# Weight-chunk copies asked for two releases ahead, and an ordering function with an account of all transfers and a preference per stream and tile

### What does this kernel compute?

```python
x = LN1(ALPHA*x + swiglu_half(x, ffn1_w_gu, ffn1_w_down))     # 1024 -> 2*2816 -> 1024
q, k, v, gu, gv = split(x @ w_in)                             # 1024 -> 2560
A = diff_attention(q, k, v)       # 4 heads, two maps, ALiBi, chunk-causal
G = gelu(gu) * (tril(W_s) @ LN(gelu(gv)) + b)                 # 128-position chunks
x = LN2(ALPHA*x + concat(A, G) @ w_out)
x = LN3(ALPHA*x + cross_attention(x, mem_k, mem_v, wq, wo))   # 256 memory tokens
x = LN4(ALPHA*x + swiglu_half(x, ffn2_w_gu, ffn2_w_down))
```

### What does the change do?

SyncE counts the releases it has walked over (`turns`). At each one, `copy_out` asks for every copy of a chunk not yet asked for, up to the chunk that stands `AHEAD` - 1 = 1 place behind the turn's own in the plan, instead of the released chunk alone. Everything else in the device code of the engines is as it was. The ordering function gets a queue (`other`, `serve`) in which transfers that are not weights take time (`MB` us for a megabyte) from the same account as the chunks, start values for the first loads, a hold on the release of a chunk that is being copied out (`HELD`), and, for the one preference of 0.15 us for the mid stream, a table of preferences by stream and tile (`BONUS`). The order of units on all engines is what comes out of it.

```diff
+AHEAD = 2
-SOON = 0.15
+SOONS = (0.0,) * 9
+BONUS = {
+    "mid": (0.2, 0.15, 0, 0.15, 0.1, 0.05, 0.05, 0.6, 0.15),
+    "norm": (0, 0.05, 0.1, 0.15, 0.4, 0.3, 0.2, 0.3, 0),
+    "head": (0.4, 0, 0.15, 0.2, 0.2, 0.4, 0.05, 0.4, 0.1),
+    "gate": (0, 0.3, 0, 0, 0, 0, 0.3, 0, 0.4),
+    "smp": (0.05, 0.3, 0, 0.4, 0, 0.05, 0.15, 0.2, 0.15),
+    "mem": (0.15, 0.1, 0.3, 0.3, 0.05, 0.3, 0.1, 0.05, 0),
+}
-CAST, COPY, BACK = 3.6, 1.8, 1.7
+CAST, COPY, BACK = 3.5, 1.7, 1.7
 LANDS = 2.2
+HELD = 1.0
+MB = 3.3
...
     def chunk(self, n, key):
-        start = max(self.freed[n - NSLOT] if n >= NSLOT else 0.0, self.dma)
+        start = self.serve(self.freed[n - NSLOT] if n >= NSLOT else 0.0)[0]
...
         for key in work.acquire:
+            queue = self.serve(self.freed[self.count - NSLOT] if self.count >= NSLOT else 0.0)[1]
             self.dma = self.chunk(self.count, key)
+            self.queue = queue
             self.used[key] = self.used.get(key, 0) + 1
             self.count += 1
+            if self.used[key] == written(*key):
+                self.held[key[0][:2]] = max(start, self.dma + LANDS) + HELD
...
         for _ in range(work.release):
-            self.freed.append(end)
+            self.freed.append(max([end] + [self.held.pop(k) for k in [weight_of(unit)] if k in self.held]))
...
+    def other(self, t, mb):
+        self.queue = sorted(self.queue + [(t, MB * mb)])
+        return t + MB * mb + 2 * LANDS
+
+    def serve(self, t):
+        dma, queue = self.dma, list(self.queue)
+        while queue and queue[0][0] <= max(dma, t):
+            at, took = queue.pop(0)
+            dma = max(dma, at) + took
+        return max(dma, t), queue
...
+        if u == ("gu", 1, 0, 0, "g", 0):
+            self.other(end, 3.0)
+        elif u[0] == "consts":
+            self.other(end, 1.5)
...
         if u[0] == "gu" and u[1] == 2 and u[4:] == ("u", 3) and u[3] == NFC - 1 and u[2] + 2 < len(ORDER):
-            self.done[("xT", ORDER[u[2] + 2])] = end + 16.0
+            self.done[("xT", ORDER[u[2] + 2])] = max(end + 12.0, self.other(end, 2.0))
...
-    clock.done[("xT", ORDER[0])] = 12.0
-    clock.done[("xT", SMP)] = 14.0
-    clock.done[("xT", ORDER[1])] = 130.0
+    clock.done[("xT", ORDER[0])] = 16.5
+    clock.done[("xT", SMP)] = 18.0
+    clock.dma = 7.0
...
+        here = streams["mid"][0][1] if streams["mid"] else len(ORDER)
...
-                key = (max(clock.ready(work) - SOON * (name == "mid"), clock.now), rank)
+                key = (max(clock.ready(work) - BONUS.get(name, SOONS)[here], clock.now), rank)
...
+            def copy_out(upto):
+                for i in range(copied[0], min(upto, len(M.plan))):
+                    if M.written(i):
+                        w, j = M.plan[i]
+                        sp.wait_ge("w", i)
+                        e.dma_start(out=scr[w][j, :, :], in_=ring[M.slot[i]][:, :]).then_inc(*M.landed("scr%d" % M.slot[i], ("w_out", i)))
+                copied[0] = max(copied[0], upto)
 
             def refill(unit):
                 for i, n in M.released.get(unit, []):
-                    w, j = M.plan[i]
-                    if M.written(i):
-                        sp.wait_ge("w", i)
-                        e.dma_start(out=scr[w][j, :, :], in_=ring[M.slot[i]][:, :]).then_inc(*M.landed("scr%d" % M.slot[i], ("w_out", i)))
+                    turns[0] += 1
+                    copy_out(max(i + 1, turns[0] + AHEAD))
```

More of the change, by code:

```diff
@@ L292, with weight_of, __init__ @@
 ACT5, DVE5, POW = 0.60, 0.69, 1.13
-CAST, COPY, BACK = 3.6, 1.8, 1.7
+CAST, COPY, BACK = 3.5, 1.7, 1.7
 LANDS = 2.2
+HELD = 1.0
+MB = 3.3
+def weight_of(u):
+    if u[0] in ("gu", "gs"):
+        return "gu"
+    if u[0] == "dn":
+        return "dn"
+    if u[0] in ("mk", "mv"):
+        return "wk" if u[0] == "mk" else "wv"
+    return u[1][:2] if u[0] == "out" else "wq" if u[0] == "qc" else "wi"
 class Work:
-    def __init__(self, deps=(), pe=0.0, ops=(), takes=(), acquire=(), release=0):
-        self.deps, self.pe, self.ops, self.takes, self.acquire, self.release = deps, pe, ops, takes, acquire, release
+    def __init__(self, deps=(), pe=0.0, ops=(), takes=(), acquire=(), release=0, wait=()):
+        self.deps, self.pe, self.ops, self.takes, self.acquire, self.release, self.wait = deps, pe, ops, takes, acquire, release, wait
 def work_of(u):
@@ L408, in work_of @@
         ev = [("g", t, j, i) for i in range(pairs(t))]
-        return Work([x1], 8 * nb * MM2, [("ACT", ACT5, v) for v in ev], [("M", None, v) for v in ev], **own("win", 8 + j))
+        return Work([x1], 8 * nb * MM2, [("ACT", ACT5, v) for v in ev], [("M", None, v) for v in ev], wait=[("vout", t, 0)] if j == 0 and not s else [], **own("win", 8 + j))
     if k == "ga":
@@ L523, in __init__ @@
         self.cached = 0.0
+        self.held, self.queue = {}, []
     def at(self, ev):
@@ L564, in run @@
         self.choice[unit] = [bank for bank, freed in taken if (bank, freed) not in [(fixed, ev) for _, fixed, ev in work.takes]]
+        held = 0.0
         for key in work.acquire:
+            queue = self.serve(self.freed[self.count - NSLOT] if self.count >= NSLOT else 0.0)[1]
             self.dma = self.chunk(self.count, key)
+            self.queue = queue
             self.used[key] = self.used.get(key, 0) + 1
             self.count += 1
+            if self.used[key] == written(*key):
+                self.held[key[0][:2]] = max(start, self.dma + LANDS) + HELD
         end = start + work.pe
@@ L572, in run @@
         for _ in range(work.release):
-            self.freed.append(end)
+            self.freed.append(max([end] + [self.held.pop(k) for k in [weight_of(unit)] if k in self.held]))
         t = end + HOP if work.pe else max([0.0] + [self.at(v) for v in work.deps])
+        t = max([t] + [self.at(v) for v in work.wait])
         for engine, took, ev, *into in work.ops:
@@ L584, in run @@
         self.follow(unit, end)
-    def follow(self, u, end):
+    def other(self, t, mb):
[7 more added lines that the diff above has]
+        return max(dma, t), queue
+    def follow(self, u, end):
+        if u == ("gu", 1, 0, 0, "g", 0):
+            self.other(end, 3.0)
+        elif u[0] == "consts":
+            self.other(end, 1.5)
+        elif u[0] == "wk_":
+            self.other(end, 0.5 if u[1] < SMP else 0.1)
+        elif u[0] == "wv_":
+            self.done[("vout", u[1], u[2])] = self.other(self.at(("v", u[1], u[2], 1)), 0.5 if u[1] < SMP else 0.1)
+        elif u[0] in ("mk", "mv"):
+            self.other(end, 0.25)
+        elif u[0] == "gu" and u[1:] == (1, 0, 12, "g", 0):
+            self.done[("xT", 1)] = max(end + 12.0, self.other(end, 2.0))
+        elif u == ("lnb", 0, SMP, 0):
+            self.other(self.at(u), 0.5)
         if u[0] == "gu" and u[1] == 2 and u[4:] == ("u", 3) and u[3] == NFC - 1 and u[2] + 2 < len(ORDER):
-            self.done[("xT", ORDER[u[2] + 2])] = end + 16.0
+            self.done[("xT", ORDER[u[2] + 2])] = max(end + 12.0, self.other(end, 2.0))
         elif u[0] == "xf":
-            self.done[("x_f", u[1])] = end + 12.0
+            self.done[("x_f", u[1])] = max(end + 8.0, self.other(end, 2.0))
         elif u[0] == "lnb" and u[2] != SMP and u[3] == blocks(u[2]) - 1:
@@ L595, in follow @@
                 self.done[v] = self.at(u)
+                self.other(self.at(u), 1.0)
         elif u[0] == "sc" and u[2] == 0 and u[1] % NQ == 0:
-            self.done[("memx", u[1])] = end + 8.0
+            self.done[("memx", u[1])] = max(end + 8.0, self.other(end, 1.0))
         if u[0] == "sl":
@@ L609, in follow @@
             self.done[("y", u[2])] = self.at(u) + 8.0
+            self.other(self.at(u), 2.0)
         elif u[0] == "sb":
@@ L623, in cache @@
         self.cached = max(self.cached, t) + 5.0
+        self.other(t, 1.0)
         self.done[("kv", n)] = self.cached + LANDS
@@ L2058, in sp_program @@
             sp = Engine(e, M)
-            gb_last = [None, None]
+            gb_last, copied, turns = [None, None], [0], [0]
+            def copy_out(upto):
[5 more added lines that the diff above has]
+                copied[0] = max(copied[0], upto)
             def refill(unit):
                 for i, n in M.released.get(unit, []):
-                    w, j = M.plan[i]
-                    if M.written(i):
-                        sp.wait_ge("w", i)
-                        e.dma_start(out=scr[w][j, :, :], in_=ring[M.slot[i]][:, :]).then_inc(*M.landed("scr%d" % M.slot[i], ("w_out", i)))
+                    turns[0] += 1
+                    copy_out(max(i + 1, turns[0] + AHEAD))
                     if n < len(M.plan) and not M.cast(n):
```

### What does the profiler show before the change?

How to read it: one execution, slowest core, us unless ns; L and a number is a source line. 1 busy time by engine, 2 the same in 40 slices (tenths; PEclk the granted TensorE clock), 3 DMA queues, 4 the chain that set the end, 5 groups by cost and what they waited for, 6 DMA issues and landing times.

```text
span 3285.5 us, 62806 instructions; the slowest of 8 cores (3255.3 to 3285.5 us)
## 1 busy us (share of the span) xinstructions
PE 3079.9 (94%) x23380; PEld 1964.7 (60%) x23380; DVE 1660.9 (51%) x3413; ACT 1047.7 (32%) x1584; POOL 257.3 (8%) x411
## 2 busy tenths in 40 slices
PE   6997786989999999999999999999999999989796
PEld 3664464466645656565765766566665757547555
DVE  3344524555344655347447564466644565354643
ACT  1023123522135232552243231533225331653210
POOL 1111101110000000000002011010100000000000
PEclk9999998999999999999999999999999999999798
DMA  9986886787886665437488887777754455436433
GB/s 168 199 180 135 194 194 152 164 194 196 241 210 161 193 195 165 142 123 229 157 206 195 217 226 202 197 197 210 202 159 132 155 184 173 135 111 192 149 122 103
DMA packets 178607, 579.68 MB, mean 176 GB/s; under 512 B 21250, under 2 KB 34692, under 8 KB 172936
## 3 DMA queue, kind: packets, MB, share of 16 engines
q1 hardware_dynamic: 131976, 439.59, 40.4%
q0 software_dynamic: 46336, 136.08, 25.9%
HBM read 624.22 MB, written 87.43 MB: 217 GB/s over the span
## 4 chain that ended last, share of the span: by engine, by line
PE 82%; DMA 12%; DVE 3%; issue 2%; ACT 1%; SPq 1%; POOL 0%; DVEq 0%; POOLq 0%; ACTq 0%
PE psa L1027 20%; PE psd L1027 11%; PE psa L1072 10%; PE psd L1072 5%; PE pso L1120 5%; PE pso L1263 4%; PE pso L1108 4%; PE pss L1108 4%; PE pss L1120 3%; PE pss L1244 2%; PE pso L1027 2%; DMA scr_dn<-sb_ring 2%; DMA scr_gu<-sb_ring 1%; DMA sb_ring<-w_gu 1%; PE pso L1072 1%
## 5 line engine op out<-in xcount | busy, mean ns | idle before, releaser
L1027 PE MATMUL psa<-sb_xb,sb_ring 128*128 128x512 bf16 x3352 | 813.3, 382 | 19.9 <-DMA sb_xb<-xpT 17.1
L1072 PE MATMUL psa<-sb_ring,sb_hT 128*128 128x256 bf16 x3476 | 549.7, 274 | 11.4 <-DMA sb_ring<-w_dn 8.8
L1027 PEld LDWEIGHTS psa<-sb_xb,sb_ring 128*128 128x128 bf16 x3352 | 313.9, 98 | 348.1 <-issue 34.8
L1027 PE MATMUL psd<-sb_xb,sb_ring 128*128 128x512 bf16 x1976 | 495.7, 381 | 12.5 <-DVE sb_sg L1641 5.3
L1072 PEld LDWEIGHTS psa<-sb_ring,sb_hT 128*128 128x128 bf16 x3476 | 335.2, 98 | 57.4 <-issue 14.7
L1431 ACT ACTIVATE sb_sg<-psa 128x512 f32<-128x512 f32 x216 | 129.0, 597 | 685.3 <-PE psa L1027 683.9
L1072 PE MATMUL psd<-sb_ring,sb_hT 128*128 128x256 bf16 x1804 | 340.6, 274 | 6.2 <-DMA sb_ring<-w_dn 6.2
L1027 PEld LDWEIGHTS psd<-sb_xb,sb_ring 128*128 128x128 bf16 x1976 | 181.5, 98 | 196.5 <-issue 22.9
L1641 DVE SCALAR_TENSOR_TENSOR sb_sg<-sb_sg,psa 128x512 f32<-128x512 f32 x216 | 148.1, 686 | 250.3 <-ACT sb_sg L1431 250.0
L1646 DVE TENSOR_TENSOR sb_hT<-psa,sb_sg 128x512 bf16<-128x512 f32 x203 | 139.5, 688 | 121.6 <-PE psa L1027 120.8
L1072 PEld LDWEIGHTS psd<-sb_ring,sb_hT 128*128 128x128 bf16 x1804 | 175.6, 98 | 28.6 <-issue 7.3
(11 more groups left out here) (352 smaller groups left out, 3922.1 us busy)
## 6 DMA issues: line engine op xcount, KB each, us to landing
sb_ring<-scr_gu SPq DMA_DIRECT2D x276, 512.0 KB, 4.3
sb_ring<-scr_dn SPq DMA_DIRECT2D x139, 512.0 KB, 4.1
sb_ring<-w_gu POOLq DMA_DIRECT2D x76, 512.0 KB, 7.5
sb_gb<-lng SPq DMA_DIRECT2D x32, 1024.0 KB, 7.6
sb_ring<-scr_win SPq DMA_DIRECT2D x61, 512.0 KB, 5.5
scr_gu<-sb_ring SPq DMA_DIRECT2D x44, 512.0 KB, 7.3
sb_ring<-w_dn POOLq DMA_DIRECT2D x37, 512.0 KB, 9.2
sb_r<-xp SPq DMA_DIRECT2D x32, 512.0 KB, 8.8
```

The costliest lines, as they stand in the source:

```text
L1027: op = e.matmul(acc["gu"][:, 0:T], lhsT=s[:, c:c + 128], rhs=src[:, kc, 0:T], start=kc == 0, stop=kc == KC - 1)
L1072: op = e.matmul(acc[pr][:, b % 2 * 256:b % 2 * 256 + 256], lhsT=h[:, fc, b * 128:(b + 1) * 128], rhs=s[:, lin % 8 * 256:lin % 8 * 256 + 25 ...
```

### How fast was the old version?

| | before |
|---|---|
| median of 3 runs | 3304.22 us |
| the three runs | 3304.22, 3383.78, 3295.44 us |
| the profiled execution, own time | 3287.05 us |
| its span (slowest core; all cores 3255.3 to 3285.5) | 3285.5 us |
| TensorE busy | 3079.9 us (94%) |
| VectorE, ScalarE, GpSimd busy | 1660.9, 1047.7, 257.3 us |
| chain that ended last | TensorE 82%, DMA 12%, VectorE 3% |
| mean granted TensorE clock of that core | 0.974 |
| moved by DMA | 579.68 MB |

### What happened to the run time?

The edit saved 1.6% of the run time.

The changed kernel is faster: the ratio of its times to those before is 0.9842, with a 95% interval of 0.9813 to 0.9872. The medians are 3244.97 us against 3299.83 us before (four runs each), and by the ratio about 52 us are gone. The profiled executions lie 40 us apart (spans 3285.5 and 3245.1 us), as the one before was among the fastest of its kernel.

What follows compares the result with a forecast made beforehand. The prediction took TensorE, at the granted clock, to bound the kernel, leaving only idle time and clock to win. Its terms 22 + 5 + 8 = 35 us, from about 3297 us, gave 3262 us, range 3220 to 3305.

Steps and rivals of the forecast that it cites:

- The middle stretch: Middle 1840 us, at clock 1.00: TensorE is busy 1825.9 us, so only 14 us can be had there.
- Copies asked for earlier: First 960 us, where chunks are cast and copied out: half of some 45 us of ring waits goes, 22 us.
- a fuller TensorE that keeps its clock: First 960 us, clock 0.95: less idle TensorE keeps its clock longer; 5 us taken of a possible 40 us.
- The other order: Last 486 us, where sample work, norms and the last tile compete: 8 us of 67 idle; no dependency removed.
- The way to the other side: SyncE's waits for later chunks delay reads in the DMA-busy stretch, and preferences cost the middle some clock: 3320 us.

### Why was the prediction right in direction and range, and where its sum fell short?

The main cause of the measured outcome is the table of preferences (`BONUS` in the diff, one column for each tile), and its largest single piece is the column for the last prompt tile. With the table taken out and everything else kept, the kernel was no faster than before (ratio 1.0017, 0.9994 to 1.0041); with the whole change it is 1.58% faster, about 52 us. Taking out the last tile's column alone gave back 0.92%, or 30 us. That column lets the last tile's cross-attention and output projection overtake the down projection of the tile before. Behind them the norm then has 59 us with 55 us of matmuls in them to run under; before, the dense matmuls ended after 11 us, and in the 33 us that followed TensorE was busy 16. The other columns are worth 27 us. Against these stands the finer account of transfers, which costs 14 us by itself, mostly in the middle of the kernel, where the other columns make it good. The earlier copies are worth 8 us alone.

- *The forecast was 3262 us, with a range of 3220 to 3305 and 0.75 for a change within 2%.* 3245 us came out: inside the range and within 2%, but a gain half as large again as the forecast 35 us.
- *The middle stretch has only 14 us to give.* Right. Between the first outputs of tiles 1 and 4 the eight cores took 1123.6 us before and 1124.2 after, as a mean.
- *Copies asked for earlier take some 22 us of the ring's waits in the cast stretch, and the time falls by as much.* The waits did, the time did not. With the copies alone TensorE's waits for ring loads in the first 960 us fell from 50.3 to 28.0 us (means of the eight cores), but the whole kernel gained only 8 us (ratio 0.9975) and the first output of tile 1 came 10 us earlier. That the term looks met is luck: up to that output the whole change gained 24.9 us, of which the copies alone give 10, the new order alone 4, and the rest needs both. Waits that go are not time that is won, either. On the slowest core 37 us less of ring waits (58.1 to 20.9) gave 20 us less idle time, and new waits took the rest, the longest one of 13.6 us on VectorE in the sample streams' attention; with the new order every core has such a wait, of 9.7 to 17.1 us, and before no core has one over 4 us.
- *5 us at the start from a fuller TensorE that keeps its clock.* Not shown. With the same 7254 matmuls up to the first output of tile 1, TensorE was busy 1002.1 us instead of 1006.7 on the slowest cores, but over the six cores whose records are complete it was 1002.3 against 1003.6, with 7 to 10 us between the cores, and the granted clock was 0.96 in both. A plain effect of the clock stands at the end, where in the hole between tile 6 and tile 7 TensorE was busy 15 of 30 us and the mean granted clock was 0.61, so most of the stretch was at the lower of its two levels of 1.2 and 2.4 GHz; the same 128x512 matmul took up to 631 ns just behind it and 379 ns in the kernel after. The Trainium skill says on "TensorE: Matmul & The Clock Gate", Part 1, that the low state is the default and that activity releases it. This trace agrees: the clock was 0.61 in the half-idle stretch, and 1.00 in the 40 us from 3150 us on, with TensorE busy throughout.
- *The other order may take 8 us of the 67 idle ones at the end; nothing of it removes a dependency.* This is the step that missed most, in its size and in its reason. Between the first output of tile 4 and the last output every kernel with the last tile's column took 988 to 992 us and every one without it 1014 to 1017 us, so 22 to 29 us, and 23 to 27 by the means of the eight cores. No dependency has to go: the norm of the last tile was as long as before (42.4 us after, 42.9 before), but it was put where there was other work to do. The trace of before showed it in a window from 3080 to 3110 us: 30 us with TensorE half idle and the clock at 0.61, with waits on ScalarE's normed rows and on small sample work.
- *The way to the other side: SyncE waits for later chunks, or the preferences cost the middle some of its clock.* It did not come: the middle took as long as before, at clock 1.00. Something like it was found in a part that the prediction had not weighed by itself: the account of all transfers without the table made the middle 22 us longer than before (1145.9 against 1123.7 us; 19 us by the means), and with copies and account the kernel stood 0.4% above the kernel with the copies alone. So the finer account did not help by itself. The table repaired that: without its last column it is still worth 27 us against no table. Beside the whole table the account helps: with table and copies but the old account the eight cores took 2246.5 us up to the first output of tile 4, as a mean, and with the new one 2226.9.

The copies changed the time of transfers and not their amount: 579.68 MB in both profiles, with the DMA share up to the first output of tile 1 0.80 before and 0.85 after. The 188 GB/s there against 184 are the same bytes in a shorter stretch. The Trainium skill says on "DMA: Bandwidth & Descriptors", under "Issuing engines are not separate DMA queues", that transfers started by the scalar, sync or gpsimd engine run on the same 16 DMA engines and interleave. No run here tests that.

What stays open: which entries of the last tile's column are needed; whether the values of the other columns mean anything or are one fortunate order among many; and how much account and copies add beside the table. By the ratios those intervals overlap; by the means of the eight cores each adds some 20 us up to the first output of tile 4 (2246.5 us without the account, 2247.1 without the copies, 2226.9 with both), from one profiled execution of each.

### What carries over to other kernels?

When a kernel follows one fixed order, look for the places where a serial chain of other engines (here the norm, transposes and copies of the last tile, 45 us from the projection's end to the next feed-forward) stands between two blocks of matmuls, and count how much independent matmul work the order has left beside it; here an order that left 59 us before the next feed-forward, 55 of them with matmuls, instead of 11 gave 29 us without touching an instruction. A finer model of transfers in such an ordering function isn't a gain by itself (here it cost 14 us), and it should be timed apart from the preferences that are chosen on top of it, and together with them. Cut traces of different orders at events with the same work behind them and not at times: cut at 960 us the start had 14.6 us less idle time, and cut at the first output of tile 1 it had 19.8 us less. And read such stretches on every core: on the slowest cores alone the middle seemed to lose 5.6 us, which the mean of eight cores (0.6 us) does not bear out.

### What did the runs show of the hardware that was not expected?

The half-idle stretch cost more than its idle time: around the hole the clock was 0.61 for 30 us and still 0.87 in the 40 us behind it, where the next feed-forward matmuls of 128x512 first took 631 ns and then 379. Up to tile 1's output the eight cores of one execution differed by 20 us before and by 26 after, in the last stretch by 9 and 7; two pairs of kernels with the same order up to that output differed there by 5 and 9 us, while the last stretch of all kernels of one kind agreed within 4 us. The part of the kernel with DMA at 80 to 85% is the one that varies; that the DMA is the reason is not shown.
